# Moving the low-part split of some weight units from VectorE to GpSimd in an eleven-stage transformer kernel

## What was changed

The low part of five of the 202 units (ten pieces) is computed by GpSimd: the last three units of the convolution mixer (35, 36, 37), and in each hybrid layer the first unit of the attention output weights. VectorE skips those splits and waits for `lo_done` once, after the stage. In the attention ScalarE makes the high part of that unit after head group 1, where it was after group 6. In the convolution the work of gating the third unit (`gated(2)`) moves from tap 24 to tap 16 of the second tile.

```diff
@@ GpSimd
+        ATTN_OUT = [n_units - 2 * FFN2_CHUNKS * (2 - layer) - HYBRID_UNITS * (1 - layer) - 4 for layer in range(2)]
...
+            def split_low(u):
+                slot = u % 2
+                for piece in range(2):
+                    part = place_of(u, piece)
+                    pool.wait_ge(lo_done, 2 * u + piece)
+                    pool.wait_ge(hi_done, 2 * u + 1 + piece)
+                    nc.gpsimd.tensor_tensor(w_lo[slot][:, part], raw[slot][:, part], w_hi[slot][:, part].bitcast(F32),
+                                            ALU.subtract).then_inc(lo_done, 1)
...
             diagonals(0)
             diagonals(1)
-            pool.wait_ge(hi_done, 2 * (CONV_FIRST + 3) + 1)
+            split_low(CONV_FIRST + 3)
             diagonals(2)
+            split_low(CONV_FIRST + 4)
+            split_low(CONV_FIRST + 5)
...
                 for j in range(2, 8):
                     region_free()
                     bias_tile(j)
+                split_low(ATTN_OUT[layer])
@@ ScalarE, attention
-                    if j == 6:
+                    if j == 1:
                         ahead(S.u + 1)
@@ VectorE, convolution
-                def convolve_one(k, between={}):
+                def convolve_one(k, middle=None):
                     for m in range(TAPS):
-                        if m in between:
-                            between[m]()
+                        if m == 16 and middle is not None:
+                            middle()
...
                     o, done, slot = result(i == 0)
+                    if i == 0:
+                        S.split += 3
...
-                convolve_one(1, {10: lambda: ahead(CONV_FIRST + 3), 24: lambda: gated(2)})
+                convolve_one(1, lambda: gated(2))
...
-                ahead(CONV_FIRST + 5)
                 for i in range(2):
                     rest_chunk(act_hi[:, four(i), :], act_lo[:, four(i), :])
                 S.u += 2
                 add_bias(C_B)
+                dve.wait_ge(lo_done, 2 * S.split)
@@ VectorE, attention
                 outputs(6)
-                ahead(S.u + 1)
                 outputs(7)
                 S.p, S.f = base + 17, base_f + 16
                 sigs.append(base + 15)
                 S.u += 1
+                S.split += 1
                 rest_hid(4)
+                dve.wait_ge(lo_done, 2 * S.split)
```

## The computation

```python
def conformer_conv_mixer(xn, pw1_w, pw1_b, dw_w, dw_b, ln_w, ln_b, pw2_w, pw2_b):
    h = xn @ pw1_w + pw1_b
    a, gate = jnp.split(h, 2, axis=-1)
    h = a * jax.nn.sigmoid(gate)
    h = lax.conv_general_dilated(h, dw_w[:, None, :].astype(h.dtype), window_strides=(1,),
        padding=[(CONV_WIDTH - 1, 0)], ..., feature_group_count=D_MODEL) + dw_b   # CONV_WIDTH = 31
    h = layer_norm(h, ln_w, ln_b)
    h = jax.nn.silu(h).astype(xn.dtype)
    return h @ pw2_w + pw2_b

def hybrid_layer(...):
    ...
    y_t = windowed_gqa(q, k, v, rel_bias, sink) @ w_attn_out
    ...
```

## Baseline

| | |
|---|---|
| time, median of 3 runs | 2575.66 us (2574.31 to 2577.63) |
| profiled execution: own time | 2575.66 us |
| profiled execution: span | 2573.9 us |
| TensorE busy | 2428.1 us (94%) |
| VectorE busy | 1510.3 us (59%) |
| ScalarE busy | 1139.7 us (44%) |
| GpSimd busy | 142.3 us (6%) |
| `w_lo` subtractions on VectorE | 404, 860.6 us, mean 2163 ns |
| chain that ended last | PE 80%, DVE 9%, DMA 6%, ACT 3%, issue 2% |

### One profiled run, no edit

The page is one execution under the profiler, slowest core; times in us unless marked ns, Lnnn a source line. Parts: engine busy times, 40 slices in busy tenths (PEclk is TensorE's granted clock), DMA queues, the critical chain, the costliest instruction groups (busy, mean ns, idle before and its releaser), DMA issues.

```text
span 2573.9 us, 35289 instructions
## 1 busy us (share of the span) xinstructions
PE 2428.1 (94%) x14772; PEld 2166.7 (84%) x14772; DVE 1510.3 (59%) x1486; ACT 1139.7 (44%) x1119; POOL 142.3 (6%) x188
## 2 busy tenths in 40 slices
PE   7988999979999899999999999998999999989998
PEld 5766798858997789977879979997899899978997
DVE  6655545885556664576665556457644564585543
ACT  5443443324445843355444444346443443464443
POOL 0000720301000000000000000000000000000000
PEclk9999999989999999999999999999999999999999
DMA  6556455213444245535444444442444454423443
GB/s 230 167 168 165 174 196 196 99 59 147 186 176 178 80 160 196 196 137 195 183 180 193 187 160 169 179 166 100 163 177 196 163 197 180 164 103 148 180 173 129
DMA packets 68402, 424.35 MB, mean 165 GB/s; under 512 B 10832, under 2 KB 11120, under 8 KB 22464
## 3 DMA queue, kind: packets, MB, share of 16 engines
q1 hardware_dynamic: 58752, 399.83, 40.3%
q0 software_dynamic: 9536, 22.87, 3.8%
HBM read 417.40 MB, written 5.24 MB: 164 GB/s over the span
## 4 chain that ended last, share of the span: by engine, by line
PE 80%; DVE 9%; DMA 6%; ACT 3%; issue 2%; SPq 0%; POOL 0%; DVEq 0%; ACTq 0%; POOLq 0%
PE pair L676 17%; PE pair L678 16%; PE pair L677 16%; PE acc L676 8%; PE acc L677 8%; PE acc L678 8%; DMA raw<-weights 4%; DMA work<-ret_gn_b 1%; DVE w_lo L1497 1%; DVE work L1797 1%; PE pair L713 1%; DVE work L1777 1%; PE pair L865 1%; DVE work L2019 1%; PE pair L1041 1%
## 5 line engine op out<-in xcount | busy, mean ns | idle before, releaser
L1497 DVE TENSOR_TENSOR w_lo<-raw,w_hi 128x2048 fp32r<-128x2048 f32 (+1 forms) x404 | 860.6, 2163 | 315.9 <-ACT w_hi L1098 315.0
L1098 ACT ACTIVATE w_hi<-raw 128x2048 fp32r<-128x2048 f32 (+1 forms) x404 | 713.7, 1805 | 219.2 <-PE acc L678 135.3
L676 PE MATMUL pair<-act_hi,w_hi 128*128 128x256 f32 x2496 | 709.9, 284 | 8.0 <-DVE w_lo L1497 4.7
L678 PE MATMUL pair<-act_hi,w_lo 128*128 128x256 f32 x2496 | 707.7, 284 | 0.0
L677 PE MATMUL pair<-act_lo,w_hi 128*128 128x256 f32 x2496 | 707.6, 283 | 0.0
L676 PEld LDWEIGHTS pair<-act_hi,w_hi 128*128 128x128 f32 x2496 | 480.3, 192 | 11.9 <-issue 5.4
L677 PEld LDWEIGHTS pair<-act_lo,w_hi 128*128 128x128 f32 x2496 | 480.5, 192 | 2.2
L678 PEld LDWEIGHTS pair<-act_hi,w_lo 128*128 128x128 f32 x2496 | 480.2, 192 | 0.0
L676 PE MATMUL acc<-w_hi,hid_hi 128*128 128x512 f32 x848 | 336.0, 396 | 8.8 <-DVE hid_lo L1550 8.8
L677 PE MATMUL acc<-w_lo,hid_hi 128*128 128x512 f32 x848 | 332.5, 392 | 0.0
L678 PE MATMUL acc<-w_hi,hid_lo 128*128 128x512 f32 x848 | 331.7, 391 | 0.0
(11 more groups left out here) (208 smaller groups left out, 2592.6 us busy)
## 6 DMA issues: line engine op xcount, KB each, us to landing
raw<-weights SPq DMA_DIRECT2D x356, 1024.0 KB, 6.7
raw<-weights SPq DMA_DIRECT2D x48, 512.0 KB, 6.4
work<-bias_scratch POOLq DMA_DIRECT2D x32, 192.0 KB, 3.4
bias_scratch<-work POOLq DMA_DIRECT2D x4, 1024.0 KB, 48.7
work<-ret_gn_w POOLq DMA_DIRECT2D x8, 256.0 KB, 5.1
work<-ret_gn_b POOLq DMA_DIRECT2D x8, 256.0 KB, 12.1
work<-table_pool POOLq DMA_DIRECT2D x2, 1024.0 KB, 5.6
work<-table_decay POOLq DMA_DIRECT2D x2, 768.0 KB, 9.0
```

Of the source, the lines that this page charges most:

```text
L676: mm(o, a_hi, b_hi, start=start, stop=False)
L678: return mm(o, a_lo, b_hi, start=False, stop=stop)
L1098: run(w_hi[slot][:, part], raw[slot][:, part], ACT.Copy).then_inc(hi_done, 1)
L1497: tt(w_lo[slot][:, part], raw[slot][:, part], w_hi[slot][:, part].bitcast(F32), ALU.subtract).then_inc(lo_done, 1)
```

## A guess before measuring

The prediction took VectorE's almost unbroken chain of waits to bound the convolution: 21.6 us blocked against 11.3 us given back, net 10.3 us slower. With 8 us for attention, 2575.7 + 10.3 + 8 = 2594 us, range 2577 to 2607 us.

## Measured

Change in run time: +1.3%.

The changed kernel took 2607.81 us (median, 2606.49 to 2610.07) against 2575.44 us before in the same measurement: a ratio of 1.0127, interval 1.0114 to 1.014, so 32.4 us slower. The profiled execution has a span of 2603.1 us against 2573.9 us.

A forecast was written before the change was run, and what follows sets the result against it.

The forecast's parts named there:

- the reverse hold-up: VectorE's convolution taps, with two SBUF inputs, stand still while a GpSimd subtraction runs; six pieces block VectorE for 21.6 us.
- The give-back in the convolution: In the convolution, taking the splits of units 35, 36 and 37 off VectorE's chain of waits gives back 11.3 us.
- The duration of a subtraction: One GpSimd subtraction piece was estimated at 3.6 us, two inputs at the pace of a 1.8 us memset.
- the attention term: In the attention, four GpSimd pieces block VectorE's two-input steps for part of 14.4 us, taken as 8 us; nothing gained.
- The rival: The two engines interleave finely, VectorE loses little, the convolution's 11.3 us are gained: 2565 us; chance of faster 0.16.

## Afterwards

### Why the prediction had the direction right and the size too small

**The main cause.** While GpSimd computes a low part, which reads SBUF, a VectorE instruction with two SBUF inputs (a tap of 128x256 or a step of 128x4) stands still until GpSimd is done. Ten pieces of 4.6 us were put beside such instructions on the path that sets the end, and cost 4.2 to 4.6 us each, where the same pieces on VectorE had cost 2.25 us or nothing. What shows it: with three memsets in place of each subtraction (low parts left out), GpSimd was busy longer (5.4 us a piece) and the kernel took 2571.56 us, 6 us less than before; and with the two attention units alone on GpSimd the kernel took 2594.9 us (17.4 us more), but with GpSimd started 16.5 us later, beside copies from PSUM and waits for TensorE, 2574.53 us against 2575.82 us before.

**That the reverse hold-up exists was read rightly.** The prediction took it from ten of the diagonal matrices that GpSimd prepares, which took 4.2 us more in all beside 4.49 us of splits on VectorE. With the splits gone the same ten took 6.6 us in place of 10.8. The Trainium skill, "SBUF — State Buffer", section "SBUF: two separate sides", describes an exclusive lock in place of shared bandwidth; the trace agrees for the subtraction, since the first tile's taps have a median of 0.485 us and a maximum of 4.8 us, and a pair with one subtraction beside it takes 5.1 us in place of 0.89. The prediction also took over from there that the lock lasts the whole instruction; for a one-input GpSimd multiply of 5.45 us the two-input instruction on VectorE was free after 3.9 us, and there the measurement decides.

**The give-back in the convolution was sized well.** 11.3 us were named: two units of 4.5 us and about half of the third. With memsets on GpSimd the stage went from 120.05 to 110.55 us, 9.5 us shorter, with about 1.9 us of hold-ups of one-input instructions by the memsets in it, which makes 11.4 us. In the changed kernel the stage grew by 12.2 us against 25.4 us of holds; of these 13.2 us, 1.7 us are luck with TensorE's clock (16 matmuls took 3.71 us in place of 5.39) and 11.5 us are the give-back.

**The duration of a subtraction was too low.** It was put at 3.6 us, from two passes of a 1.8 us memset; it is 4.6 us, of which 4.2 us fall on VectorE in the convolution: 25.4 us in place of 21.6. With the 11.3 us given back that makes a net loss of 14.1 us for the stage, where 10.3 us were forecast; with the convolution part alone the stage grew by 14.4 us in the trace, and the kernel took 2588.54 us, 11.0 us more (7.2 to 15.7 us by the interval). The figure of 4.5 us in the Trainium skill's "GPSIMD Engine Reference", section 3.1, for an add of this size, agrees with the 4.6 us of the trace.

**The step that failed is the attention term.** The prediction took 8 us for both layers: it assumed that of the 14.4 us of GpSimd's work there only part would fall on VectorE's two-input steps, and no row stood behind that part. With the attention part alone in the kernel before, it took 2594.9 us, 17.4 us more. GpSimd's first piece began just as VectorE reached a 128x4 two-input instruction, and its second just before the next such one; between them only 0.17 us of work ran. So both pieces counted nearly in full, 4.75 + 4.34 us where 0.16 + 0.16 had stood, 8.8 us a layer. All the rest of the head group's chain hangs on those small instructions: ScalarE's exponentials waited 10.53 us for them. A smaller part came behind the stall: TensorE, busy 1.67 us in 10, had a granted clock of 0.52 in the next 7 us of the first layer, and VectorE then waited 0.9 us for its scores and up to 0.8 us more for its outputs. In the second layer that makes the 8.8 us a 10.4; in the first, 8.7 us by the trace, it was offset by a wait of 0.87 us for TensorE before the stall, which the profiled execution before had and the one after had not.

**The rival** of the prediction was that the engines interleave finely and the 11.3 us are kept, 2565 us. It fell: the taps stood still for 4.2 us a piece. With memsets, where GpSimd doesn't read, the kernel took 2571.56 us.

The measured 2607.81 us lies 0.8 us above the range given, 2577 to 2607 us; with 17.4 us in place of 8 for the attention the sum would have been 2603 us, and with the 25.4 us of holds in the convolution too, 2607 us. The two parts timed alone add up to 28.4 us and not 32.4 us; their intervals cover the difference, and whether the parts act on each other stays open.

### What to carry to other kernels

GpSimd is no free helper for a loaded VectorE: before work is moved there, look at what VectorE runs in those microseconds. Beside VectorE's copies from PSUM and its waits the move cost nothing here (2574.53 against 2575.82 us); beside two-input SBUF instructions a subtraction of 4.6 us on GpSimd took 4.2 to 4.6 us from VectorE, even from an instruction of 0.16 us. Count a hold-up in full unless the order of instructions shows what fills it, and look ahead of the experiment for the reverse sign in the trace: GpSimd instructions that grow beside VectorE's subtractions.

### What the runs showed of the hardware beyond that

- GpSimd's writes hold a VectorE instruction of another kind: beside a memset of 1.8 us a one-input `TENSOR_SCALAR` from SBUF to SBUF took 1.84 us in place of 0.17, and another 1.97 in place of 0.45, while two-input instructions ran on at 0.16 us. The Trainium skill, "SBUF — State Buffer", section "Who interferes with whom", has `tensor_scalar` among the operations that can take both ports, and two-input ones as contending with GpSimd's reads alone; the runs agree.
- A GpSimd multiply by a constant on 128x2048 took 5.45 us, longer than the two-input subtraction's 4.6 us. It let a two-input VectorE instruction go after 3.9 us and held a one-input one until its end.
- Two GpSimd subtractions beside VectorE's copies from PSUM took 9.23 us, as the pairs elsewhere did (9.09 to 9.61 us), and the copies their usual 0.86 us.
